# Half-swapped copies of the queries for the rotary step: eight transfers in place of eight TensorE products, and keys first in the order

## The chip, the cores and the metric

The kernel is written in Bass for one core of a Trainium2 chip. The metric is the device time of one launch in microseconds. A profile of one execution lies beside the timed runs.

## The reference, cut to what matters

One layer of a hybrid decoder runs on 264 tokens (256 of a prompt, 8 samples). Its input projection yields, among much else, 16 query heads and 4 key heads of 64 features each. Both are normed and rotated:

```python
def rope(x, pos):
    half = x.shape[-1] // 2
    ...
    x1, x2 = xf[..., :half], xf[..., half:]
    return jnp.concatenate([x1 * cos - x2 * sin, x2 * cos + x1 * sin], axis=-1).astype(x.dtype)

def qkv_prep(q, k, v, pos, lw):
    q = rope(rms_norm(q.reshape(b, L, ATT_HEADS, ATT_HEAD_DIM), lw['att_q_norm_g']), pos)
    k = rope(rms_norm(k.reshape(b, L, ATT_KV_HEADS, ATT_HEAD_DIM), lw['att_k_norm_g']), pos)
```

Beside it run a Mamba-2 scan (32 heads, decays within chunks), cross-attention over a memory, three gated branch projections, an output projection and a mixture of 32 experts.

## The kernel before, in words

Activations lie feature-major: a tile is 128 features (two heads) by T = 264 tokens. The queries are eight tiles (`Q`), the keys two (`KR`). The five engines have their instructions written out by hand, in program order, and meet through semaphores. There is no scheduler, so what stands ahead in an engine's program has to finish first.

The part that matters is the projection loop for z and the gates, `for i in range(40)`, which stands once in the program of each compute engine. "Step i" below is one pass of it. In step i TensorE does the following, in this order:

- for i up to 3 it turns four tiles of x to token-major (`tokens_of_x`, L880; step 0 has this ahead of the projection), and in step 4 it turns B and C (`tokens_of_bc`, L887 and L892), both after the projection tile
- it makes projection tile i: 8 products (L551), each of which the trace shows as two matmul records, so 16
- for i from 1 to 8 it computes the scan output of head group i-1 (`ssd_y(i - 1)`, L703 and L707), for which it waits on `decay_ready` from VectorE
- for i below 10 it serves query or key tile i in `qk(i)`: the sum of squares of each head into bank 6 (`qk_ss`, L718) and the half-swapped copy of the tile, by a product with a signed permutation, into bank 7 (`qk_rot`, L720). Before the change tiles 0 to 7 are queries, and 8 and 9 are keys

VectorE, in step i: `decays(i - 1)` (L2088, waits for ScalarE's `decay_exp`, and TensorE's `ssd_y(i - 1)` waits for it), `rotated(i - 1)` (L2109, multiplies by the norm), `segments(i)` (L2080 and L2081, for i below 8; ScalarE waits for it), `tokens_of_x(i)` (L2061, takes the turned tiles out of banks 6 and 7), `y_add(i - 1)` (L2094, waits for `ssd_y(i - 1)`), and `rotate(i)` (L2101, L2103, L2104: swapped copy by sine, tile by cosine, sum). In step 9 four instructions `xd_weighed` (L2221) stand behind `rotate(9)`.

ScalarE, in step i: takes projection tile i out of its bank (L1526), its half of the decays (`decays_exp(i)`, L1652 to L1657), and then the norm factor of tile i (`rstd`, L1533 and L1535), which frees bank 6 and waits until `rotated(i - 1)` is done.

GpSimd's queue issues, ahead of and in this loop, the broadcast loads of the scan's row sums (L1461, `ab_in`), and once all ten tiles are rotated it doubles the keys by four SBUF to SBUF transfers (L1489). SyncE's queue loads the weights in chunks of 256 columns into three buffers (L1276): the chunk of z tiles 6 and 7 is issued when the buffer of tiles 0 and 1 is free. TensorE waits for all ten tiles and for the doubled keys at step 14, where the window attention begins.

Of the kernel before, what the change touches and what calls it, by code (L numbers as in the profile page):

```python
# [8 lines left out]
P = 128  # L9
# [116 lines left out]
def build_program(nc, ins, outs):  # L126
    ctx = ExitStack()
    with ctx:
# [55 lines left out]
        def tiles(name, w, a=0, b=None, rows=P):  # L184
            return at(name, a, b, rows).rearrange("p (j w) -> p j w", w=w)
# [59 lines left out]
        KR, KSQ, QSQ = tiles("G", T, 2760, 3288), tiles("G", T, 3288, 3816), tiles("G", T, 3816, 5928)  # L245
        VF = tiles("G", T, 5120, 5648)

        EXB = at("TQ", 0, 2 * XS_T * BATCH_S).rearrange("p (a j b) -> p a j b", a=2, b=BATCH_S)
# [272 lines left out]
        def _(pe):  # L521
# [189 lines left out]
            def qk(j):  # L711

                src, sq = (Q[:, j, :], QSQ[:, j, :]) if j < 8 else (KR[:, j - 8, :], KSQ[:, j - 8, :])
                if j == 0:
                    pe.wait_ge(sem("qk_squared"), 2)
                    pe.wait_ge(sem("qk_scaled"), 2)
                b = opened(("qk_ss", j), 6)
                full(pe.matmul(b[:, 0:T], tab("half_ones"), sq, start=True, stop=True), ("qk_ss", j))  # L718
                b = opened(("qk_rot", j), 7)
                full(pe.matmul(b[:, 0:T], tab("rot"), src, start=True, stop=True), ("qk_rot", j))  # L720

# [531 lines left out]
        def _(sp):  # L1253
# [24 lines left out]
            def load_ring(r):  # L1278
# [27 lines left out]
                sp.dma_start(dst, src).then_inc(sem(f"ring_in{r % 2}"), 16)  # L1306

            load_chunk(0)
            sp.dma_start(at("tab"), ins["tables"]).then_inc(sem("tables_in"), 16)
# [4 lines left out]
            for n in range(2, number[("swa", 0)]):  # L1314
                m = n - first_z
                while r < 19 and m >= (6 if r == 0 else (17 + r) / 2 if r < 12 else (21 + r) / 2):
                    load_ring(r)
                    r += 1
                load_chunk(n)
            while r < 19:  # L1320
                load_ring(r)
                r += 1
# [198 lines left out]
        def _(act):  # L1521
# [137 lines left out]
            for i in range(42):  # L1659
# [40 lines left out]
                if i == 9:  # L1700
                    wait_filled(act, ("qk_ss", 7))
                    wait_drained(act, ("mq", 7))
                    a.activation(QSQ, MQ, ACT.Square).then_inc(sem("mq_squared"), 1)
# [182 lines left out]
        def _(dve):  # L1886
# [211 lines left out]
            def rotate(j):  # L2098
                src = Q[:, j, :] if j < 8 else KR[:, j - 8, :]
                b = wait_filled(dve, ("qk_rot", j))  # L2100
                drains(v.tensor_tensor(TQ, b[:, 0:T], tab("sin"), ALU.mult), ("qk_rot", j))  # L2101
                wait_drained(dve, ("qk_rot", j))
                link(v.tensor_tensor(src, src, tab("cos"), ALU.mult))  # L2103
                link(v.tensor_tensor(src, src, TQ, ALU.add))  # L2104

            def rotated(j):
                src = Q[:, j, :] if j < 8 else KR[:, j - 8, :]
                dve.wait_ge(sem("rstd"), 7 + j)
                done(dve, v.tensor_tensor(src, src, RS, ALU.mult), "qk_ready")  # L2109
# [90 lines left out]
            for i in range(40):  # L2200
                if 1 <= i < 9:
                    decays(i - 1)
                if 1 <= i < 11:
                    rotated(i - 1)
# [6 lines left out]
                if 1 <= i < 9:  # L2211
                    y_add(i - 1)
                if i < 10:
                    rotate(i)
# [349 lines left out]
def _tables():  # L2564
# [11 lines left out]
    for m in range(P):  # L2576
        if m % 64 < 32:
            rot[m + 32, m] = -1.0
        else:
            rot[m - 32, m] = 1.0  # L2580
# [7 lines left out]
    put("cos", np.tile(np.cos(ang), (4, 1)))  # L2588
    put("sin", np.tile(np.sin(ang), (4, 1)))
    put("first_g", np.arange(GROUPS, 0, -1)[None, :])  # L2590
# [120 lines left out]
```

## Time and profile before

| | |
|---|---|
| time of three runs | 818.21 us median (816.57 to 819.12) |
| profiled execution | 815.86 us, span 814.0 us |
| TensorE busy | 751.5 us (92%) |
| VectorE busy | 511.2 us (63%) |
| ScalarE busy | 322.5 us (40%) |
| step 0 to the start of step 10 (208.24 to 271.77 us) | 63.5 us |

The busy shares are means over stages with different limits. Steps 1 to 9 of the loop are the stage that the change touches, so there the row of each instruction counts, not the share over the span.

### The profile page before, as it was taken

Reading aid. Unit: us, or ns where it says so; the run is one execution under the profiler, and the core shown is the slowest. Engines: PE = TensorE matmul, PEld = TensorE weight load, DVE = VectorE, ACT = ScalarE, POOL = GpSimd, SP = SyncE. Lnnn points to the kernel's source line nnn. Section 1 sums busy time; section 2 is a strip of 40 time slices with the busy share of each in tenths; the row PEclk is TensorE's granted clock in tenths of the full one; section 3 lists DMA queues with packets and bytes.
Section 4 is the critical chain, followed back from the end, with each engine's and each line's share of the span. In section 5 each row is a group of like instructions: output and inputs, shape, how many; then the busy total and the mean of one; then the engine's idle time right before and its main releaser. Section 6 shows DMA issues by size and latency. Waiting matters only on the chain.

```text
span 814.0 us, 14233 instructions
## 1 busy us (share of the span) xinstructions
PE 751.5 (92%) x5888; PEld 605.6 (74%) x5888; DVE 511.2 (63%) x894; ACT 322.5 (40%) x653; POOL 28.5 (4%) x54
## 2 busy tenths in 40 slices
PE   5999999999999998999998979999989999867976
PEld 4999999999777885668875979999955555433432
DVE  5862889984688548998869797577552333303322
ACT  4454446544466343654664655344321110100000
POOL 0000000000100100001000000000000000000000
PEclk9999999999999999999999999999989999989899
DMA  9445454665635548889899695855969999999995
GB/s 369 167 161 209 155 199 165 221 228 194 211 106 213 193 184 304 337 302 326 318 367 385 224 348 191 317 197 192 403 265 396 420 421 421 420 420 422 420 421 218
DMA packets 33845, 232.58 MB, mean 286 GB/s; under 512 B 3920, under 2 KB 4200, under 8 KB 7136
## 3 DMA queue, kind: packets, MB, share of 16 engines
q1 hardware_dynamic: 27936, 199.56, 63.2%
q0 software_dynamic: 5840, 32.05, 10.7%
q8 instruction: 49, 0.80, 0.4%
q14 instruction: 20, 0.16, 0.1%
HBM read 216.72 MB, written 15.37 MB: 285 GB/s over the span
## 4 chain that ended last, share of the span: by engine, by line
PE 64%; DMA 16%; DVE 10%; SPq 5%; ACT 4%; issue 2%; POOL 0%; DVEq 0%; ACTq 0%; POOLq 0%
PE bank L563 16%; PE bank L960 12%; PE bank L551 12%; DMA M<-in_w_exp_gate 7%; SPq L1405 5%; PE bank L1134 4%; DMA M<-in_w_exp_down 3%; PE bank L620 3%; DMA M<-in_mem_v 2%; DMA out_p_ssm<-M 1%; DVE at_r L235 1%; PE bank L1180 1%; PE bank L1112 1%; ACT M L1721 1%; PE bank L1189 1%
## 5 line engine op out<-in xcount | busy, mean ns | idle before, releaser
L235 DVE TENSOR_TENSOR at_r<-W,at_r 128x1024 fp32r<-128x1024 f32 x100 | 121.1, 1222 | 68.3 <-ACT at_r L1550 44.5
L551 PE MATMUL bank<-HN,W 128*128 128x264 f32 x640 | 150.6, 389 | 0.0
L563 PE MATMUL bank<-at_r,at_r 128*128 128x264 f32 (+1 forms) x1152 | 142.4, 286 | 0.9 <-ACT M L1526 0.9
L563 PEld LDWEIGHTS bank<-at_r,at_r 128*128 128x128 f32 x1152 | 141.2, 190 | 1.4 <-DVE at_r L235 1.2
L551 PEld LDWEIGHTS bank<-HN,W 128*128 128x128 f32 x640 | 119.9, 190 | 24.1 <-issue 3.8
L960 PE MATMUL bank<-at_r,at_r 128*128 128x264 f32 x960 | 121.1, 288 | 1.5 <-DVE M L2355 0.8
L960 PEld LDWEIGHTS bank<-at_r,at_r 128*128 128x128 f32 x960 | 119.2, 191 | 2.3 <-issue 1.0
L1526 ACT ACTIVATE M<-bank 128x264 f32<-128x264 f32 (+4 forms) x110 | 43.7, 407 | 147.9 <-PE bank L551 70.7
L1134 PE MATMUL bank<-M,W 128*32 128x256 f32 x1024 | 66.8, 417 | 18.3 <-DMA M<-in_w_exp_up 14.6
L1550 ACT ACTIVATE at_r<-W 128x1024 fp32r<-128x1024 f32 x60 | 62.5, 1054 | 16.2 <-PE bank L563 12.3
L1134 PEld LDWEIGHTS bank<-M,W 128*32 128x32 f32 x1024 | 33.7, 119 | 46.5 <-DMA M<-in_w_exp_up 15.7
L1640 ACT ACTIVATE at_r<-W 128x1024 fp32r<-128x1024 f32 x40 | 41.3, 1054 | 45.0 <-DMA W<-in_w_br_ssm 25.4
L1189 PE MATMUL bank<-M,W 128*128 128x264 f32 x128 | 36.8, 410 | 5.4 <-DVE W L2511 1.6
L1189 PEld LDWEIGHTS bank<-M,W 128*128 128x128 f32 x128 | 20.2, 188 | 26.5 <-issue 11.6
L1721 ACT ACTIVATE M<-M 128x128 f32<-128x128 f32 x128 | 38.2, 390 | 0.0
L2520 DVE TENSOR_TENSOR HN<-HN,bank 128x264 f32<-128x264 f32 x64 | 27.5, 429 | 16.5 <-PE bank L1189 15.9
L2496 DVE SCALAR_TENSOR_TENSOR M<-bank,M 128x256 f32<-128x256 f32 x8 | 3.9, 484 | 46.8 <-PE bank L1134 46.8
L1858 ACT ACTIVATE M<-bank 128x1 f32<-128x1 f32 x8 | 1.4, 171 | 78.1 <-PE bank L1153 78.1
L1180 PE MATMUL bank<-M 128*32 128x512 f32 x256 | 29.5, 596 | 1.4 <-DMA M<-in_w_exp_down 1.4
L1965 DVE SCALAR_TENSOR_TENSOR M<-M 128x255 f32<-128x255 f32 (+2 forms) x72 | 29.9, 477 | 0.0
L2185 DVE TENSOR_TENSOR M<-M 128x2048 f32<-128x2048 f32 x8 | 18.3, 2291 | 11.6 <-ACT M L1721 11.5
L1675 ACT ACTIVATE M<-M 128x128 f32<-128x128 f32 (+1 forms) x32 | 14.1, 444 | 27.8 <-DVE M L2131 27.8
(367 smaller groups left out, 925.4 us busy)
## 6 DMA issues: line engine op xcount, KB each, us to landing
W<-in_w_in SPq DMA_DIRECT2D x42, 1024.0 KB, 5.0
M<-in_w_exp_gate SPq DMA_DIRECT2D x32, 1024.0 KB, 23.8
M<-in_w_exp_up SPq DMA_DIRECT2D x32, 1024.0 KB, 24.4
M<-in_w_exp_down SPq DMA_DIRECT2D x32, 1024.0 KB, 26.2
W<-in_w_mem_kv SPq DMA_DIRECT2D x8, 1024.0 KB, 7.1
M<-in_mem_kT SPq DMA_DIRECT2D x8, 1024.0 KB, 6.0
M<-in_state_ssm POOLq DMA_DIRECT2D x8, 1024.0 KB, 7.6
out_s_ssm<-M POOLq DMA_DIRECT2D x8, 1024.0 KB, 7.3
```

The lines of the kernel that those rows point to most:

```text
L235: return eng.tensor_tensor(low, x, high.bitcast(F32), ALU.subtract)
L551: mm = pe.matmul(bank[:, 0:n], w[:, k, P * c:P * (c + 1)], x[:, k, 0:n], start=(k == 0), stop=(k == KT - 1))
L563: mm = pe.matmul(bank[:, 0:n], w[:, k, :], x_[:, k, 0:n], start=(k + i == 0), stop=(k == KT - 1 and i == 2))
L960: mm = pe.matmul(bank[:, 0:T], w[:, k, :], x_[:, k, :], start=(first and k + i == 0), stop=(last and k == KT - 1 and i == 2))
L1134: mm = pe.matmul(psum[bank][SLOTS * j:SLOTS * (j + 1), 0:D_FF], HG[:, k, SLOTS * j:SLOTS * (j + 1)], held(kind, buf, q, k // 2)[:, QUAD * ...
L1180: mm = pe.matmul(psum[2 + half][SLOTS * j:SLOTS * (j + 1), :], ACTT[which][:, f, SLOTS * j:SLOTS * (j + 1)], held("down", buf, q, FF_T * h ...
L1189: pe.matmul(psum[6 + m % 2][:, 0:T], DOWNED[:, P * m:P * (m + 1)], BACK, start=True, stop=True).then_inc(sem("tile_filled"), 1)
L1405: sp.dma_start(piece(kind, q, j, rounds == 1), src).then_inc(arrives(kind, q, j), 16)
L1526: drains(a.activation(dst, b[0:rows, 0:n] if src is None else src(b), ACT.Copy), name)
L1550: a.activation(w_split(name, c)[0], raw_half(name, c), ACT.Copy).then_inc(sem(f"high_ready{c}"), 1)
L1640: a.activation(branch_high(h), branch_raw(h), ACT.Copy).then_inc(sem("branch_rounded"), 1)
L1721: last = a.activation(h, h, ACT.Copy, scale=EX[:, 1, j, b_:b_ + 1])
```

## The change

Six edits belong together.

1. `qk(j)` makes the half-swapped product only for j = 0 and 1. The other eight are gone from TensorE.
2. SyncE issues eight SBUF to SBUF transfers, `swap_query_halves`, between the loads of z chunks 2 and 3 (tiles 4 and 5, and tiles 6 and 7). Each copies 32 partitions of `Q` to the neighbouring 32 partitions of a free place: four of 6336 B a partition (query tiles 0 to 5, into `SQ`), four of 2112 B a partition (tiles 6 and 7, into two unused tiles of `Z`). They wait for the last product of the memory queries, for the scaled queries and for the first two row-sum loads.
3. The order of tiles is turned: keys are tiles 0 and 1, queries 2 to 9 (`ROTATED`).
4. VectorE's `rotate(j)` of a query reads the copy from SBUF rather than from PSUM, after a wait for all eight transfers, and it moves from the end of step j to step j+1, between `decays(j)` and `rotated(j)`.
5. The sign of the rotation moves from the permutation into the sine table.
6. ScalarE's squaring of the memory queries waits for tile 9's sum of squares where it waited for tile 7's (it writes the place that these read).

```diff
             def qk(j):
-                src, sq = (Q[:, j, :], QSQ[:, j, :]) if j < 8 else (KR[:, j - 8, :], KSQ[:, j - 8, :])
+                sq = KSQ[:, j, :] if j < 2 else QSQ[:, j - 2, :]
...
-                b = opened(("qk_rot", j), 7)
-                full(pe.matmul(b[:, 0:T], tab("rot"), src, start=True, stop=True), ("qk_rot", j))
+                if j < 2:
+                    b = opened(("qk_rot", j), 7)
+                    full(pe.matmul(b[:, 0:T], tab("rot"), ROTATED[j], start=True, stop=True), ("qk_rot", j))
...
+            def swap_query_halves():
+                wait_filled(sp, ("mq", 7))
+                sp.wait_ge(sem("qk_scaled"), 2)
+                for u in range(2):
+                    sp.wait_ge(sem(f"ab_in{u}"), 16)
+                for own, first, end in QP:
+                    for a in range(0, P, 32):
+                        b = a ^ 32
+                        sp.dma_start(own[a:a + 32], Q[b:b + 32, first:end, :]).then_inc(sem("queries_swapped"), 16)
...
                 load_chunk(n)
+                if m == 2:
+                    swap_query_halves()
...
             def rotate(j):
+                src = ROTATED[j]
+                if j < 2:
...
+                else:
+                    dve.wait_ge(sem("queries_swapped"), 128)
+                    own, first, _n = QP[(j - 2) // 6]
+                    link(v.tensor_tensor(TQ, own[:, j - 2 - first, :], tab("sin"), ALU.mult))
                 link(v.tensor_tensor(src, src, tab("cos"), ALU.mult))
                 link(v.tensor_tensor(src, src, TQ, ALU.add))
...
                 if 1 <= i < 9:
                     decays(i - 1)
+                if 3 <= i < 11:
+                    rotate(i - 1)
                 if 1 <= i < 11:
                     rotated(i - 1)
...
-                if i < 10:
+                if i < 2:
                     rotate(i)
```

The diff does not show what then stands next to what. Three places matter. In these rows M is the one large SBUF tensor, `bank` is a PSUM bank, and `filled` and `drained` are the semaphores of a bank.

On SyncE's queue, the end of the input chunks before: row x22 ends with z chunk 2, and behind it come z chunks 3, 4 and 5 and the first memory-key load.

```order
L1276 DMA W<-in_w_in 128x2048 [waits low_ready] x22
L1276 DMA W<-in_w_in 128x2048 [waits filled2]
L1276 DMA W<-in_w_in 128x2048 [waits filled1]
L1276 DMA W<-in_w_in 128x2048 [waits filled0]
L1306 DMA M<-in_mem_kT 128x2048 [waits filled6,filled7,filled5,filled4,filled3]
```

The same place of the changed kernel:

```order
L1280 DMA W<-in_w_in 128x2048 [waits low_ready] x22
L1321 DMA M<-M 32x1584 [waits ab_in0,ab_in1,qk_scaled,filled0]
L1321 DMA M<-M 32x1584 x3
L1321 DMA M<-M 32x528 x4
L1280 DMA W<-in_w_in 128x2048 [waits filled2]
L1280 DMA W<-in_w_in 128x2048 [waits filled1]
L1280 DMA W<-in_w_in 128x2048 [waits filled0]
L1310 DMA M<-in_mem_kT 128x2048 [waits filled6,filled7,filled5,filled4,filled3]
```

The eight transfers stand ahead of z chunk 3 with nothing of their own behind them.

On TensorE, the end of step 2 and step 3 up to its own `qk`, before:

```order
L718 MATMUL bank<-M 128x264 [waits drained6]
L720 MATMUL bank<-M 128x264 [waits drained7]
L551 MATMUL bank<-HN,W 128x264 [waits drained0,chunk_in2]
L551 MATMUL bank<-HN,W 128x264 x7
L880 MATMUL bank<-M 128x128 [waits drained6]
L880 MATMUL bank<-M 128x128 x3
L880 MATMUL bank<-M 128x128 [waits drained7]
L880 MATMUL bank<-M 128x128 x3
L703 MATMUL bank<-M 64x256 [waits drained5,decay_ready]
```

The same place of the changed kernel:

```order
L721 MATMUL bank<-M 128x264 [waits drained6]
L554 MATMUL bank<-HN,W 128x264 [waits drained1,chunk_in2]
L554 MATMUL bank<-HN,W 128x264 x7
L884 MATMUL bank<-M 128x128 [waits drained6]
L884 MATMUL bank<-M 128x128 x3
L884 MATMUL bank<-M 128x128 [waits drained7]
L884 MATMUL bank<-M 128x128 x3
L706 MATMUL bank<-M 64x256 [waits drained5,decay_ready]
```

One product per step is gone; what is left keeps its order and its waits.

On VectorE, from `y_add(1)` at the end of step 2 into step 3 before, where `rotate(2)` ends step 2:

```order
L2094 SCALAR_TENSOR_TENSOR M<-M,bank 128x256 [waits filled5]
L2094 SCALAR_TENSOR_TENSOR M<-M,bank 128x256
L2101 TENSOR_TENSOR M<-bank,M 128x264 [waits filled7]
L2103 TENSOR_TENSOR M<-M 128x264 [waits drained7]
L2104 TENSOR_TENSOR M<-M 128x264 [waits vector_chain]
L2088 TENSOR_TENSOR M<-M 128x1536 [waits decay_exp,vector_chain]
L2109 TENSOR_TENSOR M<-M 128x264 [waits rstd,decay_ready]
L2080 TENSOR_SCALAR M<-M 128x256 [waits ab_in3,filled5,qk_ready]
```

The same place of the changed kernel:

```order
L2111 SCALAR_TENSOR_TENSOR M<-M,bank 128x256 [waits filled5]
L2111 SCALAR_TENSOR_TENSOR M<-M,bank 128x256
L2105 TENSOR_TENSOR M<-M 128x1536 [waits decay_exp]
L2124 TENSOR_TENSOR M<-M 128x264 [waits queries_swapped,decay_ready]
L2125 TENSOR_TENSOR M<-M 128x264 [waits vector_chain]
L2126 TENSOR_TENSOR M<-M 128x264 [waits vector_chain]
L2131 TENSOR_TENSOR M<-M 128x264 [waits rstd,vector_chain]
L2097 TENSOR_SCALAR M<-M 128x256 [waits ab_in3,filled5,qk_ready]
```

The three instructions of the rotation went from ahead of the decays to behind them, and `segments(3)` (the last row) stands directly behind them now.

## Rows read from the trace of the kernel before

**Rows 1.** Windows of steps 1 to 4 and of steps 5 to 9.

```profile
core 0: us, PE busy (x) PEld busy (x) DVE busy (x) ACT busy (x) POOL busy (x), PEclk, DMA share, GB/s
212.70:242.90 30.20, 29.23 (x185) 23.02 (x184) 24.99 (x50) 19.82 (x45) 2.63 (x5) 1.00 0.41 141
242.90:271.80 28.90, 28.90 (x166) 22.66 (x165) 22.32 (x45) 15.91 (x36) 1.60 (x3) 1.00 0.54 201
```

**Rows 2.** Timeline of TensorE, ends of steps 3 and 9, and step 6 (start us, us, instruction).

```profile
233.62 0.71 PE L718 MATMUL bank<-M 128*128 128x264 f32 x2
234.17 0.61 PE L720 MATMUL bank<-M 128*128 128x264 f32 x2
234.62 3.72 PE L551 MATMUL bank<-HN,W 128*128 128x264 f32 x16
...
249.03 3.72 PE L551 MATMUL bank<-HN,W 128*128 128x264 f32 x16
252.68 0.65 PE L703 MATMUL bank<-M 128*64 128x256 f32 x4
254.13 0.71 PE L718 MATMUL bank<-M 128*128 128x264 f32 x2
254.68 0.61 PE L720 MATMUL bank<-M 128*128 128x264 f32 x2
255.12 3.72 PE L551 MATMUL bank<-HN,W 128*128 128x264 f32 x16
...
271.77 3.72 PE L551 MATMUL bank<-HN,W 128*128 128x264 f32 x16
```

**Rows 3.** Timeline of VectorE, at the end of step 2 and the start of step 3.

```profile
225.59 1.29 DVE L2061 TENSOR_TENSOR M<-bank,M 128x512 f32<-128x512 f32 x2
...
227.85 0.43 DVE L2101 TENSOR_TENSOR M<-bank,M 128x264 f32<-128x264 f32 x1 [0.19 <-PE bank L720]
...
229.25 1.76 DVE L2088 TENSOR_TENSOR M<-M 128x1536 f32<-128x1536 f32 x1
```

**Rows 4.** Timeline of VectorE, steps 5 and 6.

```profile
246.33 0.44 DVE L2109 TENSOR_TENSOR M<-M 128x264 f32<-128x264 f32 x1
...
248.22 0.87 DVE L2094 SCALAR_TENSOR_TENSOR M<-M,bank 128x256 f32<-128x256 f32 x2 [0.41 <-PE bank L707]
249.23 0.43 DVE L2101 TENSOR_TENSOR M<-bank,M 128x264 f32<-128x264 f32 x1
...
250.63 1.76 DVE L2088 TENSOR_TENSOR M<-M 128x1536 f32<-128x1536 f32 x1
252.43 0.44 DVE L2109 TENSOR_TENSOR M<-M 128x264 f32<-128x264 f32 x1
```

**Rows 5.** Timeline of ScalarE, the last part of the decays in steps 2 and 5.

```profile
227.04 0.83 ACT L1657 ACTIVATE M<-M 128x768 f32<-128x768 f32 x1
...
249.29 0.83 ACT L1657 ACTIVATE M<-M 128x768 f32<-128x768 f32 x1
```

**Rows 6.** Timeline of GpSimd's queue: row-sum loads, and the doubling of the keys.

```profile
205.21 2.14 POOL L1461 DMA_DIRECT2D M<-ac_rows  x4 [3.86 <-DMA ac_rows<-M]
278.72 2.37 POOL L1489 DMA_DIRECT2D M<-M  x4 [15.05 <-DVE M L2109]
286.15 0.62 POOL L1491 DMA_DIRECT2D out_p_swa_kT<-M  x1 [5.06 <-DMA M<-M]
```

**Rows 7.** Transfers issued from 205 to 300 us: count, KB each, median us to landing.

```profile
W<-in_w_in SPq DMA_DIRECT2D x7, 1024.0 KB, 5.0
M<-M POOLq DMA_DIRECT2D x4, 132.0 KB, 2.9
```

**Rows 8.** The chain that ended last, pieces in order of time behind the stage.

```profile
296.01 12.16 DMA out_p_ssm<-M
...
666.31 3.64 PE bank L1134 x64
```

**Rows 9.** The group of the half-swapping products, 205 to 300 us, by form.

```profile
L720 PE MATMUL bank<-M 128*128 128x264 f32 x20 | 6.2, 391 | 0.0
```

More of the change, by code:

```diff
@@ L246, in build_program @@
         VF = tiles("G", T, 5120, 5648)
+        QP = [(tiles("SQ", T, 0, 6 * T), 0, 6), (Z[:, 14:16, :], 6, 8)]
+        ROTATED = [KR[:, j, :] for j in range(2)] + [Q[:, j, :] for j in range(8)]
         EXB = at("TQ", 0, 2 * XS_T * BATCH_S).rearrange("p (a j b) -> p a j b", a=2, b=BATCH_S)
@@ L1700, in _ @@
                 if i == 9:
-                    wait_filled(act, ("qk_ss", 7))
+                    wait_filled(act, ("qk_ss", 9))
                     wait_drained(act, ("mq", 7))
@@ L2098, in rotate @@
             def rotate(j):
[L2099 to L2102, printed above, removed]
+                src = ROTATED[j]
+                if j < 2:
+                    b = wait_filled(dve, ("qk_rot", j))
+                    drains(v.tensor_tensor(TQ, b[:, 0:T], tab("sin"), ALU.mult), ("qk_rot", j))
+                    wait_drained(dve, ("qk_rot", j))
+                else:
+                    dve.wait_ge(sem("queries_swapped"), 128)
+                    own, first, _n = QP[(j - 2) // 6]
+                    link(v.tensor_tensor(TQ, own[:, j - 2 - first, :], tab("sin"), ALU.mult))
                 link(v.tensor_tensor(src, src, tab("cos"), ALU.mult))
@@ L2106, in rotated @@
             def rotated(j):
-                src = Q[:, j, :] if j < 8 else KR[:, j - 8, :]
+                src = ROTATED[j]
                 dve.wait_ge(sem("rstd"), 7 + j)
@@ L2577, in _tables @@
         if m % 64 < 32:
-            rot[m + 32, m] = -1.0
+            rot[m + 32, m] = 1.0
         else:
@@ L2588, in _tables @@
     put("cos", np.tile(np.cos(ang), (4, 1)))
-    put("sin", np.tile(np.sin(ang), (4, 1)))
+    put("sin", np.concatenate([-np.sin(ang), np.sin(ang)] * 2, 0))
     put("first_g", np.arange(GROUPS, 0, -1)[None, :])
```

## The prediction, made before the changed kernel ran

> **What bounds the kernel now.** I read the windows first. In steps 1 to 4 TensorE is busy 29.23 of 30.20 us and VectorE 24.99; in steps 5 to 9 TensorE is busy all 28.90 of 28.90 us and VectorE 22.32, with the granted clock at 1.00, its upper level of 2.4 GHz [rows 1]. So TensorE sets the time of this stage, and VectorE stands close behind it. The chain of work that ended last is what tells whether a microsecond saved here reaches the end: behind this stage it goes from the states on TensorE to the store of p_ssm (12.16 us), and much later it is on TensorE again, at 666.31 us, in the experts [rows 8]. Each of these starts on an event that TensorE's progress sets. I take it that a shift at step 10 is passed on whole.
>
> The timelines of the two engines then give the length of one step. On TensorE a step in the steady part (step 6, from one L551 to the next) is 255.12 - 249.03 = 6.09 us: 3.65 for the projection tile, 1.45 for the scan output, 0.55 for L718, and 0.44 for L720 [rows 2]. On VectorE the same step is 252.43 - 246.33 = 6.10 us, in which the row of `y_add` carries an idle time of 0.41 us [rows 4]. Its own work is therefore 5.69 us.
>
> **The change, part by part.**
>
> *The eight products.* L720 costs TensorE what lies from its start to the next L551: 234.62 - 234.17 = 0.45 us in step 3, and 255.12 - 254.68 = 0.44 in step 6 [rows 2]. The eight that go are those of steps 2 to 9, so at most 8 x 0.445 = 3.56 us.
>
> *VectorE's rotation.* It keeps three instructions. The one that read PSUM lasts 0.43 us [rows 4] and there is no row that times it alone with both inputs in SBUF; the multiplication by the norm (L2109), which has the same shape and reads SBUF, lasts 0.44 [rows 4]. I cost the swap of the source at nothing. One rotation, from L2101 to L2088, is 250.63 - 249.23 = 1.40 us; the decays, from L2088 to L2109, are 1.80 [rows 4]; `rotated` with `segments`, from L2109 to the end of its idle-free part, are 248.22 - 0.41 - 246.33 = 1.48; `y_add` is 249.23 - 248.22 = 1.01. The sum is 5.69 again.
>
> *The new order.* A VectorE step needs 5.69 us and a TensorE step 6.09 - 0.44 = 5.65. The two are now equal within 0.04, so the gain per step can't be more than 6.09 - 5.69 = 0.40 for long, and each handover between the engines counts. I follow them step by step.
>
> - Step 2 has no rotation on VectorE, and TensorE starts step 3's projection 0.45 us sooner. `decays(2)` stood behind `rotate(2)` at 229.25 [rows 3]; now it stands behind ScalarE's L1657, which ends at 227.04 + 0.83 = 227.87 [rows 5], so it starts at about 228.0 and ends at 229.8.
> - Step 3: `rotate(2)`, 1.40, to 231.2; `rotated(2)` with `segments(3)`, 1.48, to 232.7; the first half of `tokens_of_x(3)`, half of 1.29 [rows 3], to 233.35. TensorE, which begins 0.45 sooner, would be at L718 at 233.62 - 0.45 = 233.17 [rows 2], and L718 waits for just that half, since both use bank 6. It starts at 233.45. This takes 0.28 back: step 4 starts 0.45 + 0.45 - 0.28 = 0.62 us sooner than before.
> - Step 4: VectorE has no tokens to take and catches up. TensorE gains its whole 0.45: 1.07.
> - Steps 5 to 8: `decays` of each step ends just where TensorE wants it. In step 6 before, it ended at 250.63 + 1.76 = 252.39 and TensorE took it up at 252.68 [rows 2, 4]. The order is now decays, rotation, norm, segments, `y_add`; ScalarE's L1657 waits for the segments, and takes 0.83 us [rows 5] while VectorE does `y_add`, 1.01, so VectorE need not wait for it. The step is VectorE's 5.69 rather than 5.65: a gain of 0.40 each, 1.6 in all: 2.67.
> - Step 9: TensorE has neither a scan output nor a wait, and gains 0.44. Sum at the start of step 10: 3.1 us. Projection tile 10, at 271.77 before [rows 2], starts at about 268.7.
>
> *The last steps.* `rotate(9)` and `rotated(9)` move behind `xd_weighed`. The four L1489 transfers start on the last `rotated` at 278.72 [rows 6], which comes sooner now, and nobody needs them before step 14. I cost this at nothing.
>
> *The transfers.* Issued when the second row-sum load has landed. That load is issued a quarter of 2.14 us into the row at 205.21 [rows 6]; by the 1 MB weight loads, 5.0 us to landing [rows 7], it lands near 210.7. The eight carry 128 x (6336 + 2112) B = 1.08 MB. The nearest rows below are those 1 MB loads: 5.0 us, so landing at 216. Above: the four transfers of 132 KB that double the keys take from 278.72 to 286.15, 7.4 us for 0.54 MB [rows 6], with rows of 1056 B; at that rate 14.9 us, landing at 226. `rotate(2)` asks for them at 229.8. Both ends are in time, so the cost is nothing. The first row is the nearer one, as the size is the same and the runs are long.
>
> That each of the eight touches 32 partitions on either side is what speaks against them. The Trainium skill (SBUF — State Buffer, "Door 1: The DMA port swizzle") states that 32 partitions reach only 8 of the 16 ports, with 189 GB/s measured at 1 MiB; by that, an estimate, the eight need 5.7 us and land near 217. No row here has a transfer of that shape.
>
> *SyncE's queue.* Z chunk 3 stands behind the eight. Its buffer is free only when TensorE has made tile 1 (near 216.3), and its tiles 6 and 7 are wanted from 249.03 [rows 2]; even 10 us late it would cost nothing.
>
> **The sum.** The profiled execution took 815.86 us (span 814.0); less 3.1 it would be 812.8. It lies 2.3 us under the median of the three runs, 818.21. Against that median the forecast is 815.1 us, 0.38% less. I count 0.3%, 2.5 us, as what a measurement of this kernel can tell from no change.
>
> **The rivals.**
>
> *VectorE becomes the bound, and handovers eat half.* The margin in the walk above is 0.04 us a step in the wrong direction. If ScalarE's L1657 starts 0.1 to 0.2 late after the segments and VectorE waits for it in each step from 3 to 8, the step is 5.85 instead of 5.69 and six of the gains shrink from 0.40 to 0.24: 3.1 - 6 x 0.16 = 2.1 us, 816.1. For it: VectorE has 0.19 of idle time in step 2 [rows 3] and 0.41 in step 5 [rows 4], no more. Against it: 1.01 us of `y_add` covers 0.83 of ScalarE. A chance of 0.22.
>
> *The gain is given back behind step 14.* The chain waits 12.16 us for the store of p_ssm [rows 8], where a 1 MB load takes 5.0 [rows 7]; it shares the transfer engines with weight and key loads, and the keys' doubling now moves against them. If it landed 3 us later relative to its issue, the whole gain would be gone: 818.2. Against it: the weight loads start on TensorE's tiles and the store on TensorE's states, so both shift alike. A chance of 0.14.
>
> *Slower: the copies come late.* If the eight transfers land behind 229.8, VectorE stands at `rotate(2)`, and behind it in its queue stand `segments(3)`, for which ScalarE waits, and `tokens_of_x(3)`, for which TensorE's L718 waits with no margin. Each microsecond then costs one. The gain of 3.1 is used up at a landing of 232.9, and at 235.4 the kernel is slower by 0.3%. With the first issue at 210.7 that needs 24.7 us, against 5.0 and 14.9 from the rows; a landing at 236 gives 821.3. This would be a queue that deals 32 partitions to few engines. A chance of 0.09.
>
> *More than the products.* TensorE's step has short gaps at the waits; were the wait on bank 7 worth another 0.1 us in each of eight steps, and VectorE's order no hindrance, the gain would be 3.6 + 0.8 = 4.4: 813.8. A chance of 0.07.
>
> **How the numbers follow.** The forecast has 0.48: a gain of 2.7 to 3.6 us, so 814.6 to 815.5 before the scatter of a median, for which the three runs (816.57 to 819.12) allow some 0.8 either way: 813.8 to 816.3 is its own range. To hold 8 in 10 the range reaches down over "more than the products" with some scatter, 813.4, and up over the VectorE rival and the gain given back, 818.7. Faster by over 0.3% (under 815.76): most of the forecast's 0.48, all of 0.07, a little of the VectorE rival, 0.52. Slower by over 0.3% (over 820.66): 0.08 of the late copies and 0.03 of a store that gives back more, 0.11. The rest, 0.37, is no change that can be told.
>
> **What the profile after would show.** The group of L720 with 4 records in place of 20 [rows 9]. TensorE's steps 5 to 8 at 5.65 to 5.75 us and a start of projection tile 10 at 268.5 to 269. No idle time at VectorE's `rotate(2)` put down to a transfer. A wait of TensorE's L718 in step 3 for VectorE's tokens. VectorE with nearly no idle time in steps 5 to 8. The chain behind step 14 with the same waits as before, about 3 us sooner.
>
> **What would make it wrong.** TensorE's step near 5.9: then a handover between ScalarE and VectorE was mis-sized. Idle time at `rotate(2)`: the transfers. A step 10 at 268.7 with an unchanged end: the passing on.

## The result, and the profile after

The changed kernel takes 812.93 us (median of 17 runs, 809.5 to 817.35). The kernel before, run beside it on the same chip, takes 816.12 us (17 runs, 810.08 to 819.32, the three of the first table among them). The ratio is 0.9953, with a 95% interval of 0.9935 to 0.9972: between 2.3 and 5.3 us faster. The profiled execution took 813.12 us, with a span of 811.2 us against 814.0.

The stage that the change touches goes from the start of projection tile 0 to the start of tile 10. It took 63.53 us before (208.24 to 271.77). The windows of the changed kernel, steps 1 to 4 and 5 to 9 (window; its length; busy time of each engine with its instructions; granted clock; share of the DMA engines; GB/s), answer to [rows 1]:

```profile
213.16:242.20 29.04, 27.96 (x179) 21.86 (x178) 24.43 (x49) 19.41 (x44) 2.63 (x5) 1.00 0.58 188
242.20:268.90 26.70, 26.70 (x156) 20.78 (x156) 24.43 (x48) 16.04 (x36) 1.60 (x3) 1.00 0.60 218
```

Both windows are shorter, by 1.16 and 2.20 us. TensorE is still busy for the whole of the second, so it still sets the time there. VectorE is now busy 24.43 of 26.70 us, where it had 22.32 of 28.90: the four `xd_weighed`, which before began behind this window at 273.45, begin at 267.15 now, ahead of the last rotation, so 1.75 us of them fall into it. The timeline of TensorE, which answers to [rows 2]:

```profile
220.00 0.71 PE L721 MATMUL bank<-M 128*128 128x264 f32 x2 [0.72 <-DVE M L2078]
...
226.81 0.39 PE L710 MATMUL bank<-M 128*64 128x128 f32 x4
227.12 0.71 PE L721 MATMUL bank<-M 128*128 128x264 f32 x2
227.67 3.72 PE L554 MATMUL bank<-HN,W 128*128 128x264 f32 x16
...
233.33 0.39 PE L710 MATMUL bank<-M 128*64 128x128 f32 x4
233.83 0.71 PE L721 MATMUL bank<-M 128*128 128x264 f32 x2
234.38 3.72 PE L554 MATMUL bank<-HN,W 128*128 128x264 f32 x16
...
247.90 3.72 PE L554 MATMUL bank<-HN,W 128*128 128x264 f32 x16
...
253.00 0.71 PE L721 MATMUL bank<-M 128*128 128x264 f32 x2
253.55 3.72 PE L554 MATMUL bank<-HN,W 128*128 128x264 f32 x16
...
268.86 3.72 PE L554 MATMUL bank<-HN,W 128*128 128x264 f32 x16
```

L554, L706, L710, L721 and L724 are the lines that were L551, L703, L707, L718 and L720. Step 6 is 253.55 - 247.90 = 5.65 us, where it was 6.09, and the sum of squares (L721) is followed at once by the next projection tile. Tile 10 starts at 268.86, and tile 0 started at 208.71, so the stage takes 60.15 us: 3.38 less. VectorE in steps 3, 5 and 6, against [rows 3, 4] (L2124 is the swapped copy times the sine, L2105 the decays, L2131 the norm, L2111 `y_add`, L2078 the tokens of x):

```profile
228.37 1.76 DVE L2105 TENSOR_TENSOR M<-M 128x1536 f32<-128x1536 f32 x1 [0.25 <-ACT M L1674]
230.17 0.43 DVE L2124 TENSOR_TENSOR M<-M 128x264 f32<-128x264 f32 x1
...
233.08 1.29 DVE L2078 TENSOR_TENSOR M<-bank,M 128x512 f32<-128x512 f32 x2
...
248.67 0.87 DVE L2111 SCALAR_TENSOR_TENSOR M<-M,bank 128x256 f32<-128x256 f32 x2
249.54 1.76 DVE L2105 TENSOR_TENSOR M<-M 128x1536 f32<-128x1536 f32 x1
251.34 0.44 DVE L2124 TENSOR_TENSOR M<-M 128x264 f32<-128x264 f32 x1
...
252.74 0.43 DVE L2131 TENSOR_TENSOR M<-M 128x264 f32<-128x264 f32 x1
...
254.26 0.87 DVE L2111 SCALAR_TENSOR_TENSOR M<-M,bank 128x256 f32<-128x256 f32 x2
255.13 1.76 DVE L2105 TENSOR_TENSOR M<-M 128x1536 f32<-128x1536 f32 x1
```

No idle time stands in front of L2124 at 230.17: the copies were there. The decays wait 0.25 us for ScalarE in step 3 and not at all in step 6. From one start of the decays to the next is 255.13 - 249.54 = 5.59 us. The only new wait of TensorE on VectorE is that of L721 in step 3, and it carries no label. From the last L710 to L721 are 227.12 - 226.81 = 0.31 us in step 2 and 233.83 - 233.33 = 0.50 in step 3, 0.19 more: L721 starts once VectorE has taken the first half of the tokens, which begins at 233.08 and lasts half of 1.29 us. The labelled wait of L721, 0.72 us at 220.00, is in step 1 and is not new. Before the change it was:

```profile
219.53 0.71 PE L718 MATMUL bank<-M 128*128 128x264 f32 x2 [0.72 <-DVE M L2061]
```

The group of the half-swapping products, 205 to 300 us, by form, has 4 records where [rows 9] has 20:

```profile
L724 PE MATMUL bank<-M 128*128 128x264 f32 x4 | 1.3, 412 | 0.0
```

SyncE's queue, and then the lengths of the eight issues (ns, least, median and most), the starts of the first and the last, and the time from issue to landing:

```profile
211.98 6.04 SPq L1321 DMA_DIRECT2D M<-M  x8
```

```profile
L1321 SPq DMA_DIRECT2D M<-M x8: 507/592/1303, 212.0 to 217.4; - x8
DMA to landing us min/median/max: 3.6/3.9/4.7
```

They occupy the queue for 6.04 us. The last one is issued at 217.4, takes the longest, and has landed at 217.4 + 4.7 = 222.1 us, 8 us ahead of L2124. The Trainium skill (SBUF — State Buffer, "Door 1: The DMA port swizzle") rates a transfer that reaches 32 partitions at 189 GB/s, from which the prediction made an estimate of 5.7 us. The eight took 10.1 us from first issue to last landing, and 6.04 of that is their issue alone. The measurement decides; how much of it the ports took is not shown, since the row-sum loads were in flight beside them.

The chain that ended last, behind the stage, answers to [rows 8]:

```profile
293.09 11.92 DMA out_p_ssm<-M
```

It starts 2.92 us sooner by the time axis of the profile and, counted from tile 0, 3.39 us sooner. From tile 10 to the end of the span it is 542.34 us, and it was 542.23 before. Both executions had a mean granted clock of 0.981. So in this pair the whole gain reached the end. That the two agree to 0.1 us is partly luck: in the profiles of the twelve runs below the same stretch, whose code is nearly the same in all, took between 541.4 and 545.7 us. What backs the pair is the timed ratio, 2.3 to 5.3 us.

### The profile page after: what moved, and what is told of

The parts are those of the page before. It is cut to its first block, busy times and chain, and to the rows that moved or that the text cites. A ratio compares the mean times of both kernels' runs of the same rounds, so it can differ in the third digit from the quotient of the medians.

```text
span 811.2 us, 14211 instructions
## 1 busy us (share of the span) xinstructions
PE 748.2 (92%) x5872; PEld 602.8 (74%) x5872; DVE 510.9 (63%) x894; ACT 322.4 (40%) x653; POOL 28.5 (4%) x54
## 4 chain that ended last, share of the span: by engine, by line
PE 63%; DMA 16%; DVE 10%; SPq 5%; ACT 4%; issue 2%; POOL 0%; DVEq 0%; ACTq 0%; POOLq 0%
PE bank L566 16%; PE bank L964 13%; PE bank L554 12%; DMA M<-in_w_exp_gate 7%; SPq L1422 5%; PE bank L1138 4%; DMA M<-in_w_exp_down 3%; PE bank L623 3%; DMA M<-in_mem_v 2%; DMA out_p_ssm<-M 1%; PE bank L1184 1%; PE bank L1116 1%; DVE at_r L235 1%; ACT M L1738 1%; PE bank L1193 1%
## 5 line engine op out<-in xcount | busy, mean ns | idle before, releaser
L554 PE MATMUL bank<-HN,W 128*128 128x264 f32 x640 | 150.6, 389 | 0.0
L554 PEld LDWEIGHTS bank<-HN,W 128*128 128x128 f32 x640 | 119.9, 190 | 24.1 <-issue 3.8
L1567 ACT ACTIVATE at_r<-W 128x1024 fp32r<-128x1024 f32 x60 | 62.5, 1053 | 16.4 <-PE bank L566 12.4
L1865 ACT ACTIVATE W<-bank 128x512 f32<-128x512 f32 x8 | 4.8, 597 | 51.9 <-PE bank L1101 51.9
```

Of the source, the lines that this page charges most:

```text
L554: mm = pe.matmul(bank[:, 0:n], w[:, k, P * c:P * (c + 1)], x[:, k, 0:n], start=(k == 0), stop=(k == KT - 1))
L1567: a.activation(w_split(name, c)[0], raw_half(name, c), ACT.Copy).then_inc(sem(f"high_ready{c}"), 1)
```

## The experiments

The measure of most of them is the stage, tile 0 to tile 10, in one profile of each, since the rest of the kernel is left nearly untouched and its scatter is as large as the effect. Five of them were also timed in several runs.

| kernel | stage us | against before | timed ratio [95%] |
|---|---|---|---|
| before | 63.53 | | |
| changed | 60.15 | -3.38 | 0.9953 [0.9935, 0.9972] |
| products back | 63.54 | +0.01 | 1.0001 [0.9977, 1.0026] |
| order alone | 63.54 | +0.01 | |
| old place of the rotation | 59.98 | -3.55 | |
| copies two chunks later | 75.11 | +11.58 | |
| copies one chunk later | 61.91 | -1.62 | |
| changed, more VectorE | 61.71 | -1.82 | |
| before, more VectorE | 65.08 | +1.55 | |
| before, products twice | 67.54 | +4.01 | 1.0031 [1.0009, 1.0054] |
| all ten by transfers | 59.70 | -3.83 | 0.9943 [0.9925, 0.9962] |
| all ten, late order | 61.06 | -2.47 | 0.9974 [0.9952, 0.9996] |
| changed, late order | 61.33 | -2.20 | |
| all ten, both orders | 58.91 | -4.62 | 0.9934 [0.991, 0.9958] |

A stage difference divided by 816 us (-3.38 is -0.41%, +4.01 is +0.49%) lies inside the interval of each timed ratio. The intervals are 3 to 4 us wide, so this allows the stage to stand for the time in the others, and does not prove it.

### The products back on TensorE

The theory: the gain is the TensorE time of the eight products. A rival: it is the shorter handover to VectorE, which no longer waits for a bank. Here the changed kernel makes eight products again that nobody reads, of a table of constants, into the same bank, all else being as changed.

```diff
                     full(pe.matmul(b[:, 0:T], tab("rot"), ROTATED[j], start=True, stop=True), ("qk_rot", j))
+                else:
+                    pe.wait_ge(drained[7], uses[7])
+                    pe.matmul(psum[7][:, 0:T], tab("rot"), tab("cos"), start=True, stop=True)
```

> The changed kernel with eight products put back at their old place in TensorE's program; they multiply a constant table into bank 7 and nobody reads them. The transfers and the new order stay, the output is the same. 'Stage' is the time from the start of projection tile 0 to that of tile 10 in the profile: 63.53 us in the kernel before, 60.15 in the changed one. Theory (the gain is the time of the eight products on TensorE): stage 60.15 + 8 x 0.445 = 63.7 us, time near the kernel before (ratio 0.998 to 1.002). Rival (the gain is the handover of the product to VectorE through bank 7, which here stays away): stage at most 61.5.

Its TensorE, one step:

```profile
246.93 3.72 PE L554 MATMUL bank<-HN,W 128*128 128x264 f32 x16
...
252.59 0.61 PE L727 MATMUL bank<-M 128*128 128x264 f32 x2
253.03 3.72 PE L554 MATMUL bank<-HN,W 128*128 128x264 f32 x16
```

The step is 253.03 - 246.93 = 6.10 us and the stage 63.54. The median is 817.65 us against 818.26 before. With the transfers and the new order in place and only the products returned, nothing is left of the gain.

### The order alone

All ten half-swapped copies by products, keys first, rotations behind the decays; no transfers.

```diff
-                if j < 2:
-                    b = opened(("qk_rot", j), 7)
+                b = opened(("qk_rot", j), 7)
...
-                if m == 2:
-                    swap_query_halves()
```

> The order alone: keys first, each query's rotation in the next step behind the decays, but all ten half-swapped copies come from TensorE and no transfers run. Theory (TensorE bounds, order is worth nothing by itself): stage 63.5 us, within 0.2. Rival (VectorE's order carries part of the gain): stage 62.5 or less. Other rival (it hurts, since TensorE's turned tokens now wait for a bank that the rotation frees later): 64 or more.

The stage took 63.54 us, as long as before: the order by itself gives nothing and costs nothing while TensorE makes the products. Set beside the run above, which has the transfers as well, it also says that the transfers cost the stage nothing: 63.54 us with them and without them.

### The rotation at its old place

The transfers and the order of tiles as changed, but VectorE rotates tile i at the end of step i, as before.

```diff
-                if 3 <= i < 11:
-                    rotate(i - 1)
...
-                if i < 2:
+                if i < 10:
                     rotate(i)
```

> The transfers and the fewer products, but the rotation of query tile j at its old place, at the end of step j. Theory (VectorE's own work per step is 5.55 us, under TensorE's 5.65, so its order does not matter once the products are gone): stage 60.2 us, steps 5 to 8 at 5.65. Rival (the move behind the decays is what lets TensorE go on, since the decays then come sooner): steps 5 to 8 at 5.8 or more, stage 61 or more.

```profile
247.49 3.72 PE L554 MATMUL bank<-HN,W 128*128 128x264 f32 x16
...
253.15 3.72 PE L554 MATMUL bank<-HN,W 128*128 128x264 f32 x16
```

The step is 5.66 us and the stage 59.98, which is 3.55 less than before: all of the 8 x 0.445 = 3.56 us. It is 0.17 us shorter than the changed kernel, nearly the wait of 0.19 us that the new place brings to step 3. The move of the rotation is not where the gain comes from.

### The transfers later in SyncE's queue

The prediction priced late copies at one microsecond each. This puts the eight transfers behind two more chunks of weights (m == 4), and then behind one (m == 3).

```diff
-                if m == 2:
+                if m == 4:
                     swap_query_halves()
```

> The changed kernel with the eight transfers issued two weight chunks later, behind the load of z tiles 8 and 9, whose buffer is free when tile 3 is made. They are then issued from about 231.6 to 237.7 us and land near 241.6, where the first rotation of a query asks for them at 230.2. Theory of the forecast (each microsecond of lateness costs one, as TensorE's sum of squares of step 3 waits behind the rotation): 11.4 us more, stage 71.5. Rival (VectorE's idle 2 to 3 us in step 4 takes some up): stage 68.5 to 69.5.

VectorE's row of the first query rotation, then TensorE's rows behind it, then the windows of the wait and of what follows (columns as above):

```profile
242.43 0.43 DVE L2124 TENSOR_TENSOR M<-M 128x264 f32<-128x264 f32 x1 [12.39 <-DMA M<-M]
```

```profile
246.10 1.25 PE L721 MATMUL bank<-M 128*128 128x264 f32 x2 [12.46 <-DVE M L2078]
247.14 5.83 PE L554 MATMUL bank<-HN,W 128*128 128x264 f32 x16
```

```profile
233.50:246.00 12.50, 0.13 (x4) 0.00 (x0) 3.39 (x10) 1.20 (x2) 0.00 (x0) 0.67 0.54 152
246.00:250.90 4.90, 4.80 (x11) 3.74 (x12) 4.76 (x9) 1.00 (x3) 0.53 (x1) 0.50 0.29 110
```

The expectation of 71.5 us was a miss. The wait is 12.4 us and the stage is 14.96 us longer than the changed kernel's, where a slope of one would give 12.4. The rest is in the second window: the granted clock is 0.50, the lower level of 1.2 GHz. From the start of L721 to the start of L554 is 1.04 us rather than 0.55, and the projection tile takes 5.83 rather than 3.72 us: 2.6 us together. TensorE had stood still for 12.46 us before. The Trainium skill (TensorE: Matmul & The Clock Gate, "HAM oscillation — how this bites in real kernels") says that an engine left waiting for data is throttled and takes up its next work at the lower clock; by that rule, the trace agrees. A late transfer thus costs more than its lateness once the wait is long.

> The changed kernel with the eight transfers one weight chunk later, behind the load of z tiles 6 and 7. They are issued from about 217 to 223 us and land near 227, where the first rotation asks for them at 230.2. Theory (the transfers and their place in SyncE's queue cost nothing as long as they land in time): stage 60.15 us. Rival (the transfers ahead of the weight load cost something now, or they land late beside that load): stage off by more than 0.2 us either way.

```profile
216.01 0.33 SPq L1280 DMA_DIRECT2D W<-in_w_in  x1
216.51 6.36 SPq L1321 DMA_DIRECT2D M<-M  x8
```

```profile
DMA to landing us min/median/max: 8.0/8.4/8.6
```

```profile
231.01 0.44 DVE L2124 TENSOR_TENSOR M<-M 128x264 f32<-128x264 f32 x1 [1.78 <-DMA M<-M]
```

The expectation was a miss: it had the copies land near 227 us and the stage stay at 60.15. Issued right behind a weight load of 1 MB they took 8.0 to 8.6 us to land, twice as long as in the changed kernel, and VectorE waited 1.78 us. The load ahead of them is not the whole cause: in the run before this one they too stood right behind a load, issued at 231.34 us, and landed in 4.3 to 6.8 us. What else made them slow stays open. The stage is 1.76 us longer. So a short wait costs one for one, as predicted, and the changed kernel's margin rests on the place of the transfers ahead of z chunk 3.

### One more instruction on VectorE

Is VectorE, at 5.69 us a step, the bound that the prediction made it, 0.04 above TensorE's 5.65? An unused multiplication is added to each rotation, once in the changed kernel (queries) and once in the kernel before (all tiles).

```diff
                 link(v.tensor_tensor(src, src, TQ, ALU.add))
+                if j >= 2:
+                    link(v.tensor_tensor(TQ, TQ, tab("cos"), ALU.mult))
```

> The changed kernel with one more VectorE multiplication (128x264, 0.47 us with its gap, result unused) at the end of each query's rotation. It measures VectorE's own work per step by making VectorE the bound. Theory (own work 5.55 us): VectorE's steps 5 to 8 at 6.02 us from decays to decays, stage near 61.5. Rival (own work 5.69, as the forecast had it): 6.16 us, stage near 62.

```profile
250.10 1.76 DVE L2105 TENSOR_TENSOR M<-M 128x1536 f32<-128x1536 f32 x1
...
256.15 1.76 DVE L2105 TENSOR_TENSOR M<-M 128x1536 f32<-128x1536 f32 x1
```

VectorE now sets the step: 256.15 - 250.10 = 6.05 us, and TensorE waits for its decays. An added instruction takes the slot of 0.47 us between the starts of two rotation instructions, so VectorE's own step in the changed kernel is 6.05 - 0.47 = 5.58 us, the 5.59 read above, and not 5.69.

> The kernel before with the same extra VectorE multiplication in each of ten rotations. Theory (before the change a loop went through both engines: product for the copy, rotation, decays, scan output, sum of squares, product: 0.61 + 1.40 + 1.76 + 1.45 + 0.55 = 5.8 us and handovers, with 0.47 more 6.3): steps 5 to 8 at 6.3 us instead of 6.10. Rival (only VectorE's own work counts, 5.55 + 0.47 = 6.02): still 6.10, stage 63.5. The forecast's 5.69 + 0.47 would give 6.16.

```profile
253.44 0.61 PE L720 MATMUL bank<-M 128*128 128x264 f32 x2
253.88 3.72 PE L551 MATMUL bank<-HN,W 128*128 128x264 f32 x16
257.77 0.65 PE L703 MATMUL bank<-M 128*64 128x256 f32 x4 [0.16 <-DVE M L2088]
```

The kernel before comes to 6.33 us a step (259.77 - 253.44 from one L720 to the next). VectorE's work is only 5.58 + 0.47 = 6.05 us and TensorE's 6.09. What gives 6.33 is the loop through both engines: the product L720, then the rotation of that same tile, the decays behind it, the scan output that waits for them, and L718 and the next L720. It had 6.33 - 0.47 = 5.86 us against TensorE's 6.09, a slack of 0.23 us. In the changed kernel that loop does not exist, since no rotation of a query waits for a product.

### The products twice, in the kernel before

```diff
                 b = opened(("qk_rot", j), 7)
+                pe.matmul(b[:, 0:T], tab("rot"), src, start=True, stop=True)
                 full(pe.matmul(b[:, 0:T], tab("rot"), src, start=True, stop=True), ("qk_rot", j))
```

> The kernel before with each of the ten half-swapping products made twice, same result. Theory (TensorE bounds the stage and a shift at step 10 is passed on whole): stage 63.53 + 10 x 0.445 = 68.0 us, from step 10 to the end 542.2 us as before within 0.5, time 0.54% longer (ratio 1.0054). Rival (waits behind the stage take up a shift): the stretch from step 10 to the end is shorter by 1 us or more.

Ten more products lengthen the stage by 4.01 us, nine times 0.445; the tenth lies in TensorE's wait for the turned tokens in step 1, which is 0.35 us in place of 0.72. Steps 5 to 8 take 6.54 us. The median went from 816.8 to 820.31 us, ratio 1.0031 with an interval of 1.0009 to 1.0054; the stage alone asks for 1.0049. Products added cost what products removed give back. The stretch from tile 10 to the end was expected within 0.5 us of 542.2 and took 544.5, at a mean clock of 0.975 rather than 0.981. It is not shorter, as the rival asked, but it lies within the scatter of 541.4 to 545.7, so this run does not settle how much of a shift is passed on.

### The keys by transfers too, and VectorE's order

If a product is worth 0.445 us, the two of the keys should be worth 0.89. In the next kernel all ten are gone; four more transfers, ahead of the others on SyncE's queue, copy the keys into the place of the doubled keys, which is free until step 10.

```diff
+                sp.wait_ge(sem("qk_scaled"), 1)
+                for a in range(0, P, 32):
+                    b = a ^ 32
+                    sp.dma_start(KD[a:a + 32, 0:2, :], KR[b:b + 32, :, :]).then_inc(sem("keys_swapped"), 16)
```

> The changed kernel with the two key tiles swapped by transfers too: four transfers of 32 partitions x 2112 B, issued at about 200 us once the keys are scaled, into the place that holds the doubled keys later. TensorE makes none of the ten products. Theory: stage 60.15 - 2 x 0.445 = 59.3 us, ratio to the kernel before 0.9948 or less. Rival (the early transfers delay the row sums, for which VectorE's first segments already wait 0.8 us, and ScalarE behind them): stage 60 or more.

```profile
218.18 0.65 PE L706 MATMUL bank<-M 128*64 128x256 f32 x4 [0.45 <-DVE M L2106]
...
220.42 0.71 PE L721 MATMUL bank<-M 128*128 128x264 f32 x2 [0.72 <-DVE M L2079]
```

The stage is 59.70 us, 0.45 under the changed kernel where 0.89 was there to be had: step 0 gives its product's time. Step 1 turns its own into waits: 0.72 us for the tokens (L2079), as in the changed kernel, and a new 0.45 for the decays (L2106); the 0.15 that it still gives is lost again in step 2. The wait for the decays is not VectorE's doing, since VectorE had itself waited 2.13 us there for ScalarE (L1675), which waits 5.60 us for projection tile 0 and takes it out at 212.89, before it starts on them. The rival's delay is there too: VectorE's first segments waited 1.80 us for the row sums, where they waited 0.81 in the changed kernel. It costs nothing in this stage, as ScalarE's wait for tile 0 covers it. What VectorE's order can change is the wait for the tokens. So two kernels put rotation and norm behind `y_add`, where nobody waits for them, first with all ten by transfers (the edit below) and then in the changed kernel as it is.

```diff
                     decays(i - 1)
-                if 3 <= i < 11:
-                    rotate(i - 1)
-                if 1 <= i < 11:
-                    rotated(i - 1)
...
                     y_add(i - 1)
-                if i < 2:
-                    rotate(i)
+                if 1 <= i < 11:
+                    rotate(i - 1)
+                    rotated(i - 1)
```

> All ten tiles by transfers, as in v8, and on VectorE each tile's rotation and norm behind the scan's work of the next step (decays, segments, tokens, scan output, then rotation and norm). Theory (what is left to gain is TensorE's wait for the turned tokens in steps 1 to 3, which stand behind 0.47 us of norm and, in v8, 1.4 us of rotation): steps 1, 2 and 3 at 7.4, 6.52 and 6.52 us, stage 58.9 to 59.1 us, ratio to the kernel before 0.993 to 0.9945. Rival (the norm is late, so ScalarE frees the bank of the sum of squares late and TensorE waits there): stage 60 or more.

> The changed kernel (keys by TensorE, queries by transfers) with the rotation and the norm of each tile behind the scan's work of the next step. Theory: step 1 gets 0.47 us shorter and step 3 0.17 to 0.19, stage 59.5 us. Rival (TensorE waits in step 1 for something else that comes at the same time): stage 60.0 to 60.2.

VectorE and then TensorE of the second:

```profile
248.06 0.87 DVE L2111 SCALAR_TENSOR_TENSOR M<-M,bank 128x256 f32<-128x256 f32 x2 [0.65 <-PE bank L710]
...
250.25 0.43 DVE L2131 TENSOR_TENSOR M<-M 128x264 f32<-128x264 f32 x1
250.72 1.76 DVE L2105 TENSOR_TENSOR M<-M 128x1536 f32<-128x1536 f32 x1
```

```profile
252.53 0.65 PE L706 MATMUL bank<-M 128*64 128x256 f32 x4 [0.38 <-DVE M L2105]
```

Both lost: 61.06 and 61.33 us, where 58.9 to 59.1 and 59.5 had been expected. Both expectations were misses. The rival of the first, 60 or more, had the number but not the cause: the only wait of TensorE's sum of squares there is 0.2 us for the tokens, none for ScalarE's bank. Step 1 gained 0.47 us as said, but steps 5 to 8 came to 6.11 in both. There `y_add` waits for the scan output (0.65), the rotation, the norm and the decays stand behind it, and the next scan output waits for the decays (0.38): 252.53 - 248.06 = 4.47 us from `y_add` to the scan output, and the remaining 1.64 of the 6.11 from there to the next `y_add`. It is a loop through both engines, longer than the work of either; each has idle time in it.

The last kernel therefore takes each order where it is good: the late one in steps 1 to 3, where the tokens of x make VectorE late, and from step 4 on that of the changed kernel.

```diff
                     decays(i - 1)
-                if 3 <= i < 11:
+                if 4 <= i < 11:
                     rotate(i - 1)
-                if 1 <= i < 11:
                     rotated(i - 1)
...
                     y_add(i - 1)
-                if i < 2:
-                    rotate(i)
+                if i == 0:
+                    rotate(0)
+                if 1 <= i < 4:
+                    if i > 1:
+                        rotate(i - 1)
+                    rotated(i - 1)
```

> All ten tiles by transfers; in steps 1 to 3 rotation and norm stand behind the scan's work of the step, from step 4 on directly behind the decays as in the changed kernel. Theory (in steps 1 to 3 TensorE waits for the turned tokens, so the scan's work goes first; in steps 5 to 8 there are no tokens and nothing may stand between TensorE's scan output and the next decays but its own addition): steps 1 to 3 at 7.4, 6.55 and 6.7 us, steps 5 to 8 at 5.65, stage 59.1 to 59.4 us, ratio to the kernel before 0.993 to 0.996. Rival (the late norm of the first three steps makes a wait at the change of order in step 4): stage 60 or more.

TensorE's waits on VectorE between 208 and 275 us, and one step of its timeline:

```profile
PE bank L706 <- DVE M L2106: 0.5, 1, 0.5
...
PE bank L721 <- DVE M L2079: 0.2, 1, 0.2
```

```profile
251.64 3.72 PE L554 MATMUL bank<-HN,W 128*128 128x264 f32 x16
...
257.30 3.72 PE L554 MATMUL bank<-HN,W 128*128 128x264 f32 x16
```

The stage is 58.91 us, 1.24 less than the changed kernel's and a little under the 59.1 to 59.4 that were expected. The 0.5 us of L706 that is left is the wait for ScalarE's part of the decays in step 1. The median is 810.51 us (10 runs, 809.86 to 815.06) against 815.89 before, ratio 0.9934 [0.991, 0.9958]. It is faster than the kernel before; that it beats the changed kernel is shown by the stage alone, since the intervals of the two ratios overlap.

## Why the prediction was right, and where it failed

*The eight products.* 3.56 us were named as the most that they can give. Returning them cost 3.39 us against the changed kernel, and with the rotation at its old place they gave 3.55. Right.

*VectorE's own step.* This is the term that was mis-sized: 5.69 us forecast, 5.59 measured. Two parts differ. For `y_add` the prediction took the 249.23 - 248.22 = 1.01 us from its start to that of L2101 [rows 4]; in the changed kernel it has 0.87 from its start to the row behind it, the decays. For the norm with the segments it had 1.48 where 254.26 - 252.74 = 1.52 were measured. Together that is 0.10 less. L2101 read the bank of L720, and that product of before was:

```profile
248.58 0.61 PE L720 MATMUL bank<-M 128*128 128x264 f32 x2
```

It ended at 249.19. L2101 started right then, and yet its row carries no idle time: the view shows none for so short a wait, and it was counted as VectorE's work. That is a reading of three rows; the 5.58 of the run with one more instruction bears it out. TensorE's 5.65 and not VectorE's 5.69 is the step, and steps 5 to 8 gained 0.44 us each rather than 0.40.

*Step 3.* The wait of L718 for the tokens was forecast, and came. It took back 0.19 us rather than 0.28: at the start of step 4 the gain, counted from tile 0, is 26.38 - 25.67 = 0.71 us rather than 0.62. VectorE waited 0.25 us for ScalarE at 228.37, as walked through, and its tokens came 0.09 us sooner than forecast.

*The sum.* 2.67 at the start of step 9 and 3.1 at step 10 were forecast; 2.93 and 3.38 were measured, since 0.09 of step 3 and 4 x 0.04 of steps 5 to 8 were on top. That tile 10 began at 268.86, within the forecast's 268.5 to 269, is luck: tile 0 of this execution began 0.47 us later than before.

*The transfers.* Costed at nothing, and they cost nothing. The landing at 222.1 lies between the bounds of 216 and 226, and nearer the upper one: the choice of the lower row as "the nearer one" was wrong, and with one chunk more ahead of them the margin of 8 us was gone.

*The passing on.* It was taken as whole, and the one pair of profiles at the same clock agrees: 542.23 and 542.34 us from tile 10 to the end. The scatter of that stretch over the other runs is larger than the gain, so it is the timed ratio that says that the gain arrived, to within 1.5 us.

*The anchor.* This step failed, and with it the forecast of the time. The prediction subtracted the gain from the median of the three runs, 818.21 us, and gave 815.1. It allowed 0.8 us either way for the scatter of that median. With 17 runs the kernel before stands at 816.12, 2.1 us lower; less 3.1 that is 813.0 us, and the profiled execution less 3.1, 815.86 - 3.1 = 812.8, was named beside it. Measured were 812.93. So 812.93 fell just under the range, whose low end was 813.4, by the reference and not by the mechanism: of the 2.2 us between forecast and result, 2.1 are the anchor. The three runs themselves, from 816.57 to 819.12, and the profiled execution 2.3 us under their median had said that the level was not known to 0.8. Nor does a larger number of runs fix it for good: beside the experiments the kernel before was run in four more batches of 13 to 17, and their medians were 818.26, 816.8, 816.38 and 815.89 us. Against the first of these the forecast of 815.1 would have looked well placed. Why the level moves from batch to batch stays open.

*The rivals.* VectorE as the bound did not come: its step would have had to be longer by the 0.06 us that it was below TensorE's. The gain was not given back behind step 14: the store took 11.92 us where it took 12.16. The late copies did not come either, and two runs show that their price was right for a wait of 1.78 us and too low for one of 12.4. "More than the products" asked for 4.4 us; 3.38 is under the products' own 3.56.

## What to carry to other kernels

Where two engines run nearly level, take each step's length from the start of a group to the start of the same group one step later, and look for waits too short to be named before calling an engine's distance its work; what sets the step can be a loop through both engines that is longer than the work of either. A product on a busy TensorE is worth what lies from its start to the next one's, provided that what replaces it is asked for late and issued early. And a forecast of a small gain needs the level of the kernel before as well as it needs the gain: a median of three runs was off by two thirds of the gain here, and medians of later batches lay up to 2.4 us apart. So give the gain as a difference or a ratio to runs made side by side.

## What the runs showed of the hardware

*Scatter and clock.* The runs of one kernel differ by about 1%, and the granted clock goes with it: the two slowest runs of the changed kernel, 817.35 and 817.13 us, had a mean clock of 0.969, and one of 809.74 us had 0.981. Over its 17 runs time and clock have a correlation of -0.78, and a line through them gives 4.4 us less for 0.01 more of clock. In the first 100 us the kernel before and the one with the products back do the same work (window, busy times and clock; first before, then products back):

```profile
0.00:100.00 100.00, 88.60 (x692) 86.85 (x693) 61.35 (x86) 47.52 (x68) 1.45 (x6) 0.98 0.58 216
```

```profile
0.00:100.00 100.00, 88.48 (x709) 87.03 (x710) 63.44 (x90) 48.38 (x70) 1.45 (x6) 1.00 0.58 217
```

At 1.00 TensorE shows 17 matmul records more, and tile 0 starts at 206.14 us rather than 208.24. In the stage itself the clock was 1.00 in both windows of either kernel, which is why its length could be compared to a few hundredths. What makes the clock differ from run to run stays open.

*Small transfers on one queue.* In the changed kernel a transfer from 32 partitions to 32 others holds SyncE's queue for 0.51 to 1.30 us, where a weight load of 128 partitions and 1 MB mostly holds it for 0.33. Over all runs that have them, eight of them held it for 5.51 to 6.36 us. Issued ahead of the next weight load they landed in 2.9 to 5.7 us; right behind one it was 8.0 to 8.6 in one run and 4.3 to 6.8 in another.
